# An even slot plan for the attention and GLA steps woven into the gate products, with four orders of work moved

**Profiler page.** One profiled execution on the slowest core, in us unless ns is written; L12 is line 12 of the kernel. 1 busy time (PEld: TensorE's weight loads), 2 busy tenths in 40 slices (PEclk: granted clock), 3 DMA queues, 4 the chain that ended last, 5 costly groups with the idle time before them and its releaser, 6 DMA issues.

```text
span 2898.4 us, 51546 instructions
## 1 busy us (share of the span) xinstructions
PE 2792.8 (96%) x20490; PEld 2654.8 (92%) x20490; DVE 1990.5 (69%) x3171; ACT 1164.4 (40%) x1908; POOL 80.7 (3%) x55
## 2 busy tenths in 40 slices
PE   6999999999899999999999999999899999999996
PEld 6999999999899999999777887877799999999996
DVE  6799777777788777777777777787543333555555
ACT  5333333344354333344566566565420000343331
POOL 0122000000000000000000000000000000000001
PEclk9999999999999999999999999999999999999998
DMA  3455333435344343433656665565553333555564
GB/s 120 133 182 189 128 129 118 133 125 202 113 133 134 126 130 120 130 122 126 190 176 180 181 188 173 163 195 162 183 169 114 116 115 125 177 179 190 182 192 142
DMA packets 227619, 441.00 MB, mean 152 GB/s; under 512 B 24272, under 2 KB 135120, under 8 KB 226528
## 3 DMA queue, kind: packets, MB, share of 16 engines
q1 hardware_dynamic: 227424, 438.31, 47.4%
HBM read 358.10 MB, written 80.67 MB: 151 GB/s over the span
## 4 chain that ended last, share of the span: by engine, by line
PE 38%; issue 6%; DVE 4%; DMA 2%; ACT 2%; POOL 0%; SPq 0%; POOLq 0%; ACTq 0%; DVEq 0%
PE bank L1734 31%; PE bank L1931 1%; PE bank L1892 1%; DVE w_lo L1185 1%; PE bank L1951 1%; PE bank L1875 1%; PE bank L1956 1%; PE bank L1958 1%; DMA ring<-o_scratch 1%; DVE s L1452 1%; PE bank L1862 1%; ACT w_hi L839 1%; PE bank L1910 0%; DMA ring<-m_scratch 0%; DVE bl L1562 0%
## 5 line engine op out<-in xcount | busy, mean ns | idle before, releaser
L1756 PE MATMUL bank<-th,w_hi 128*128 128x272 f32 x2400 | 699.1, 291 | 14.5 <-DVE w_lo L1206 7.8
L1756 PE MATMUL bank<-tl,w_hi 128*128 128x272 f32 x2400 | 694.1, 289 | 0.0
L1756 PE MATMUL bank<-th,w_lo 128*128 128x272 f32 x2400 | 693.6, 289 | 0.0
L839 ACT ACTIVATE w_hi<-w_raw 128x1024 fp32r<-128x1024 f32 x256 | 270.7, 1058 | 677.6 <-PE bank L1734 638.8
L1185 DVE TENSOR_TENSOR w_lo<-w_raw,w_hi 128x1024 fp32r<-128x1024 f32 x256 | 313.2, 1223 | 250.9 <-ACT w_hi L839 250.5
L1756 PEld LDWEIGHTS bank<-th,w_hi 128*128 128x128 f32 x2400 | 452.7, 189 | 19.8 <-DVE w_lo L1206 10.8
L1756 PEld LDWEIGHTS bank<-tl,w_hi 128*128 128x128 f32 x2400 | 452.8, 189 | 1.0 <-issue 1.0
L1756 PEld LDWEIGHTS bank<-th,w_lo 128*128 128x128 f32 x2400 | 452.3, 188 | 0.0
L862 ACT ACTIVATE w_hi<-w_more 128x1024 fp32r<-128x1024 f32 x240 | 254.6, 1061 | 475.5 <-DVE w_more L1225 255.2
L1206 DVE TENSOR_TENSOR w_lo<-w_more,w_hi 128x1024 fp32r<-128x1024 f32 x240 | 301.4, 1256 | 125.3 <-ACT w_hi L862 123.0
L1734 PE MATMUL bank<-uh,w_hi 128*128 128x272 f32 x1024 | 316.0, 309 | 11.3 <-DVE w_lo L1185 6.4
(11 more groups left out here) (205 smaller groups left out, 4999.7 us busy)
## 6 DMA issues: line engine op xcount, KB each, us to landing
w_raw<-in_w_tiles SPq DMA_DIRECT2D x376, 512.0 KB, 4.0
w_more<-in_w_tiles SPq DMA_DIRECT2D x120, 512.0 KB, 3.3
p_scratch<-stage SPq DMA_DIRECT2D x44, 544.0 KB, 3.0
gate<-gate_scratch SPq DMA_DIRECT2D x32, 544.0 KB, 4.0
gl<-p_scratch SPq DMA_DIRECT2D x24, 512.0 KB, 5.2
gate_scratch<-stage SPq DMA_DIRECT2D x16, 544.0 KB, 3.0
gate_scratch<-stage SPq DMA_DIRECT2D x64, 136.0 KB, 4.0
o_scratch<-ob SPq DMA_DIRECT2D x16, 512.0 KB, 5.2
```

The source lines that it names most:

```text
L839: act.activation(w_hi[:, h], w_raw[:, h], ACT.Copy).then_inc(s_whi, 1)
L1756: ins = pe.matmul(out[:, 0:GAW], wt[:, k], ut[:, k], start=start and k == 0 and i == 0, stop=stop and k == HK - 1 and i == 2, skip_group_c ...
```

**Starting point.**

| | before |
|---|---|
| median of 3 runs (lowest to highest) | 2899.14 us (2898.61 to 2900.14) |
| profiled execution, its own time | 2900.14 us |
| its span in the trace | 2898.4 us |
| TensorE (PE) busy | 2792.8 us, 96% |
| VectorE (DVE) busy | 1990.5 us, 69% |
| ScalarE (ACT) busy | 1164.4 us, 40% |
| mean granted TensorE clock | 0.992 |

**Reference program.**

```python
u = rms_norm(h, norm_pre)
qa, ka, va, za, qg, kg, vg, zg, lr, ga, gg = split_cols(u @ w_in)
oa = attn(qa, ka, va, sinks)                 # banded window of 128, 16 heads, 4 key heads, ALiBi
y_a = (oa * silu(za)) @ w_branch_attn
log_a = log_sigmoid(lr @ w_forget_up + b_forget) / 16
og, new_state = gla_mix(qg, kg, vg, log_a, state)   # per chunk of 64 tokens:
#   o = scores @ v + (q * exp(b)) @ s0
#   s1 = exp(b_end) * s0 + (k * exp(b_end - b)).T @ v
y_g = (rms_norm(og, gla_norm) * silu(zg)) @ w_branch_gla
merged = sigmoid(ga + b_a) * y_a + sigmoid(gg + b_g) * y_g
h = h + rms_norm(merged @ w_out, norm_post)
```

**Change tried.** Iterations 0 to 7 get 28 slots each (7 units) instead of 21, 21, 32, 32, 32, 32, 27, 27; the last one keeps 20 slots, and 12 slots without steps still follow. `JOINED` and `LONG` are other lists. VectorE's bias and minimum of the scores runs one unit in each of steps 0 to 7 instead of two in each of steps 0, 2, 4, 6. The product with the state of the second chunk comes ahead of the next head's state products, with the counts that wait on it changed accordingly. The store of the last projection pair is issued ahead of the loads of the decay constants, the mask and the first forget block. TensorE's wait for the last taken projection sums stands ahead of the first gate products instead of behind their first slot.

```diff
--- before.py
+++ after.py
@@ -61,9 +61,9 @@
 MASKED = -1e30
 ALONE = 3
 
-SLOTS = (21, 21, 32, 32, 32, 32, 27, 27, 20)
-JOINED = (21, 25, 24, 14, 16, 18)
-LONG = (3, 6, 17, 18, 19, 20)
+PER_IT = 7
+JOINED = (21, 25, 14, 16, 24, 4, 6, 18)
+LONG = (3, 6)
 SW = 2 * P + 1
 
 
@@ -426,9 +426,10 @@
 
         def sequence(attend):
 
-            for it in range(N_IT):
-                attend(it, sum(SLOTS[:it]), SLOTS[it])
-            attend(None, sum(SLOTS), SUBS * UNITS - sum(SLOTS))
+            for it in range(N_IT - 1):
+                attend(it, PER_IT * it, PER_IT)
+            attend(N_IT - 1, PER_IT * (N_IT - 1), UNITS - ALONE - PER_IT * (N_IT - 1))
+            attend(None, UNITS - ALONE, ALONE)
 
         block = ctx.enter_context(nc.Block())
 
@@ -618,11 +619,11 @@
             sp.wait_ge(s_plo, MIX_Q)
             load_w(PASS_GATE, 1, ROW_LATE)
             load_w(PASS_GATE + 1, 0, ROW_LATE + 1)
+            store_mix(MIX - 1)
             sp.wait_ge(s_mp, MIX_Q)
             for dst, src in ((decay_raw[0:CHUNK], decay_c[0:CHUNK, 0:512]), (decay_raw[CHUNK:P], decay_c[CHUNK:P, 512:1024]), (mask[:], mask_c.rearrange("p (l t) -> p l t", l=7))):
                 sp.dma_start(dst, src).then_inc(s_bc, 16)
             load_forget(0)
-            store_mix(MIX - 1)
 
             def store_caches():
                 recent = SEQ - WINDOW
@@ -657,13 +658,13 @@
             def attend(it, first, count):
 
                 nq = DEC if it == N_IT - 1 else P
-                for steps, j in weave(count, it):
-                    unit, h, sub = (first + j) // SUBS, (first + j) // 2 % 2, (first + j) % 2
+                for steps, j in weave(SUBS * count, it):
+                    unit, h, sub = first + j // SUBS, j // 2 % 2, j % 2
                     for p, turn in TURNS:
-                        if first + j == turn - 10:
+                        if SUBS * first + j == turn - 10:
                             remake(p, range(0, XA_SLOTS))
-                        if first + j in (turn - 2, turn - 1):
-                            i = XA_SLOTS + 2 * (first + j - turn + 2)
+                        if SUBS * first + j in (turn - 2, turn - 1):
+                            i = XA_SLOTS + 2 * (SUBS * first + j - turn + 2)
                             remake(p, range(i, i + 2))
                     if sub == 0:
                         load_w(PASS_GATE + unit + 1 + h, 1 - h, row_of(PASS_GATE + unit + 1 + h))
@@ -1010,7 +1011,7 @@
                     act.activation(kt_tok[0:nq, hh], bank[2][0:nq, 0:GLA_DK], ACT.Copy).then_inc(s_tev, 1)
                 if s in (20, 22):
                     pair = (s - 20) // 2
-                    act.wait_ge(s_o, 8 * it + ((2, 4), (5, 8))[nch - 1][pair])
+                    act.wait_ge(s_o, 8 * it + 2 * nch * (pair + 1))
                     ps = bank[(3, 0)[pair]][0:nq, :].rearrange("p (i v) -> p i v", i=2)
                     for i in range(2):
                         hh = 2 * pair + i
@@ -1069,7 +1070,7 @@
                     if sub == 0 and h == 0 and unit > 0:
                         gate_tanh(unit - 1, (unit - 1) % N_LATE)
                     for p, turn in TURNS:
-                        i = 2 * (first + j - turn + 3)
+                        i = 2 * (SUBS * first + j - turn + 3)
                         if i in (0, 2):
                             remake(p, range(i, i + 2), N_LATE * p - 1)
                         elif i in (6, 8):
@@ -1444,7 +1445,8 @@
                     dve.scalar_tensor_tensor(out=zs[:, :, 0:nq], in0=th[:, :, 0:nq], scalar=1.0, in1=src,
                                              op0=ALU.add, op1=ALU.mult).then_inc(done, 1)
 
-                for u in ((s, s + 1) if s in (0, 2, 4, 6) else ()):
+                if s < 8:
+                    u = s
                     h0 = head0(u)
                     dve.wait_ge(s_sc, 8 * it + u + 1)
                     ge(dve, s_ep, 8 * it + u - 1)
@@ -1522,7 +1524,7 @@
                     for c in range(nch):
                         if c == 1:
                             dve.wait_ge(s_su, 8 * it + 2 * hh + 1)
-                            dve.wait_ge(s_o, 8 * it + max(1, 2 * hh))
+                            dve.wait_ge(s_o, 8 * it + 2 * hh + 1)
                         dve.scalar_tensor_tensor(
                             out=st[:, 1 - c, hh], in0=st[:, c, hh], scalar=ebend[:, hh, c:c + 1],
                             in1=bank[(5, 1)[c]][:, 0:GLA_DV],
@@ -1826,6 +1828,7 @@
 
 
             pe.wait_ge(s_labs, len(FORGET))
+            pe.wait_ge(s_post, 6 * MIX)
 
             def turn_gla(it, nq, nch):
                 pe.wait_ge(s_t1, it + 1)
@@ -1933,6 +1936,11 @@
 
                     pe.wait_ge(s_tev, N_T * it + (10, 12, 13, 14)[hh])
                     pe.transpose(bank[2][0:nq, 0:GLA_DK], kend[:, hh % 2, 0:nch].rearrange("p c t -> p (c t)"), ident[:]).then_inc(s_pt, 1)
+                if s in (18, 19, 20, 21) and nch == 2:
+                    hh = s - 18
+                    dst = bank[(3, 0)[hh // 2]][:, :].rearrange("p (i v) -> p i v", i=2)[:, hh % 2]
+                    pe.wait_ge(s_su, 8 * it + 2 * hh + 1)
+                    pe.matmul(dst[CHUNK:P], qb[:, hh, 1], st[:, 1, hh], start=False, stop=True, skip_group_check=True).then_inc(s_o, 1)
                 if s in (17, 18, 19, 20):
                     hh = s - 17
                     v = slice(hh * GLA_DV, (hh + 1) * GLA_DV)
@@ -1956,18 +1964,13 @@
                     pe.matmul(dst[0:nq], gsc[0:nq, hh, 0:nch].rearrange("p c t -> p (c t)"), vg[0:nq, v],
                               start=hh % 2 == 0, stop=False, skip_group_check=True)
                     pe.matmul(dst[0:CHUNK], qb[:, hh, 0], st[:, 0, hh], start=False, stop=True, skip_group_check=True).then_inc(s_o, 1)
-                if s in (18, 19, 20, 21) and nch == 2:
-                    hh = s - 18
-                    dst = bank[(3, 0)[hh // 2]][:, :].rearrange("p (i v) -> p i v", i=2)[:, hh % 2]
-                    pe.wait_ge(s_su, 8 * it + 2 * hh + 1)
-                    pe.matmul(dst[CHUNK:P], qb[:, hh, 1], st[:, 1, hh], start=False, stop=True, skip_group_check=True).then_inc(s_o, 1)
                 if s == 0 and it > 0:
                     turn_gla(it - 1, P, 2)
 
             def attend(it, first, count):
                 kts, nch, nq = shape_of(it)
-                for steps, j in weave(count, it):
-                    unit, h, sub = (first + j) // SUBS, (first + j) // 2 % 2, (first + j) % 2
+                for steps, j in weave(SUBS * count, it):
+                    unit, h, sub = first + j // SUBS, j // 2 % 2, j % 2
                     start = (it, j) == (0, 0)
                     if not start:
                         for s in steps:
@@ -1977,14 +1980,13 @@
                     if sub == 0:
                         pe.wait_ge(s_wlo, 2 * (PASS_GATE + unit) + h + 1)
                     for p, turn in TURNS:
-                        i = first + j - turn
+                        i = SUBS * first + j - turn
                         if 0 <= i < SUBS:
                             pe.wait_ge(s_ulo, NX + X_AGAIN * (p - 1) + 2 * i + 2)
                     if (h, sub) == (0, 0):
                         ge(pe, s_gz, unit - 1)
                     products(bank[6 + unit % 2], h, uh0, ul0, GAW, s_mg, h == 0, h == 1, range(sub * HK // 2, sub * HK // 2 + HK // 2))
                     if start:
-                        pe.wait_ge(s_post, 6 * MIX)
                         for s in steps:
                             step(s, it, nq, kts, nch)
 
```

**Effect.** Run time went up by 0.91%.

The changed kernel took 2925.35 us (2923.77 to 2926.93) against 2898.88 us before: 26.5 us more, a ratio of 1.0091 (95% interval 1.0074 to 1.0108). Slower, as forecast, but by three and a half times the 7.5 us that were forecast, and outside the range.

A forecast was written before the change was run, and what follows sets the result against it. TensorE was taken to set the time between the last projection and the branch products, with VectorE keeping pace slot by slot. Terms +6, +1.5, +1, 0 and -1 us summed to +7.5 us, 2906.6 us; expected 2906.5 us, between 2897 and 2918.

The forecast's parts named there:

- The order of state products: Iterations 0 to 7, TensorE: the other order of the products with the states was counted as 0 us.
- The turns: Token-group turns at slots 64 and 128 now meet dense steps (softmax, decayed products): 3 us more for each, +6 us.
- The early wait for the last sums: Before the gate products: TensorE waits ahead of its first twelve products, not behind them, so their time is lost, +1.5 us.
- The earlier store: At the start of the woven stage: issuing the last projection store earlier was counted as 0 us.
- One score pair a step: VectorE's score steps: one pair a step instead of two makes the second ready a slot later, +1 us in all.
- Relief in iterations 0 and 1: First two iterations: roomier with the slots moved there, so a gain, -1 us.

**Why the prediction had the right direction and the wrong size.**

The main cause of the measured 26.5 us is the order of the state products, about 15 us of it, which was counted as 0. Two float32 products, one writing output partitions 0 to 63 and the other 64 to 127, ran side by side on TensorE while they were neighbours in its program (starts 10 ns apart or less); with two other products between them each ran alone, in as long a time as both together before (0.57 and 0.58 against 0.58 us), and the step took 2.41 instead of 1.84 us. Three such steps in each of eight iterations at about 0.58 us are 13.9 us. With only this order put back the kernel took 2911.13 us (ratio to before 1.0038 instead of 1.0091), and with the order of the change kept but the two products made neighbours again 2912.36 us (1.0040). The Trainium skill, "TensorEngine Tiling (Array Packing)", section "Tiling Modes", says that tiles of the array run independently and that different tiles can do matmuls in parallel; the trace agrees, with two starts at 1988.55 us for halves of 64 columns. The direction of the prediction rested on other terms, the turns above all, which did hold; the largest part of the loss stood in its sum as nothing.

- **The order of state products: 0.** The prediction put the other order of these products at nothing, without a reason. This step failed outright: the moved product adds no wait of TensorE, and still its place decides whether it costs 0.58 us or nothing.
- **The turns: +6 us.** The prediction held that two of the three turns meet denser steps, where VectorE falls behind, at an estimated 3 us each. The mechanism held, the term was half of what it should be. A turn rebuilds sixteen token tiles on VectorE (four in 1.74 us, so 7.0 us in all; the 8.0 us of the prediction add up durations that overlap). With the rebuilds left out, the changed kernel took 2901.41 us, so they cost it 24 us; in the kernel before they cost 12.5 us, read from its iterations with and without a turn. The difference is 12 us, nearly all of it at the two turns that were named: 6.9 us in iteration 2 and 4.7 us in iteration 4, against 0.8 us in iteration 6. Two things were missed. The stops stand at the woven steps as well as at the token tiles: in iteration 2 VectorE waits 0.90 us for ScalarE and makes four token tiles (1.74 us) ahead of a score pair, and TensorE, which waits for that pair, stops for 3.39 us until 1566.01 us; in iteration 4 TensorE waits 6.5 us in two stops for the operands of decayed products. And the granted clock fell to half at most stops of this length: it was 0.50 from 1564.4 to 1571.1 us, so gate matmuls followed each other at 0.23 instead of 0.125 us. In the woven stage after, five of the seven stops of 2.7 to 3.6 us had a piece of 3.3 to 6.7 us at 0.50, the lower of the two levels (1.2 GHz), in them or just behind; before there were two such pieces, of 3.4 us each from 1517.2 and 2080.4 us, behind stops of 2.4 and 3.5 us.
- **The early wait for the last sums: +1.5 us.** The prediction counted that TensorE's first twelve products no longer fill part of the time that it waits. That came out as counted: it stood 2.73 us ahead of them instead of 1.18 us behind them, 1.55 us more. What was missed is the clock: the twelve ran at 0.50 and took 2.85 us (1390.84 to 1393.69 us) instead of 1.5, so what follows them began 2.9 us later than before, at 1393.69 instead of 1390.81 us.
- **The earlier store: 0.** Wrong. Issuing the store of the last projection pair earlier put the load of the first forget block behind a wait for the last tanh, so ScalarE stopped 3.4 us for that block in step 1, the high weight half it had to make next came late, VectorE waited 4.3 us for it, and TensorE 3.4 us, again with a piece at half clock. Putting back both the store and the early wait gave 2920.23 us (1.0065), with 4.8 us less in the two places concerned, and ScalarE's wait for that block was gone; what each of the two is worth alone was not run.
- **One score pair a step: +1 us.** VectorE's bias and minimum for one score pair in each step, instead of two in every second step, was estimated too small: with two pairs again the kernel took 2919.14 us (1.0068), about 6.7 us less, and an iteration without a turn 75.86 instead of 76.81 us. The second pair's minimum comes a slot later and TensorE stops 0.6 to 0.75 us for it in each iteration of the even plan.
- **Relief in iterations 0 and 1: -1 us.** More slots in the first two iterations were right in sign for one of them. At equal slots (each slot of difference counted as 1.55 us, a slot without a step) iteration 1 gained 2.2 us, and with the order of the products put back 1.9 us more, so 4.1 us. Iteration 0 lost 4.0 us; with the store and the early wait put back it still took 76.61 us, 2.0 us above the kernel before at equal slots; the order of the products takes 1.7 us of that, so little or no relief shows there.

The slot plan alone put back gave 2914.57 us (1.0047). The four single gains, 0.53% for the order of the products, 0.44% for the slot plan, 0.26% for the start and 0.23% for the score pairs, add up to 1.46%, more than the 0.91% of the whole. Part of that is shown: in the plan of before the single score pairs cost nothing in an iteration without a turn (83.56 us, 1.66 us above the kernel before, which the order of the products accounts for), so putting the plan back also takes away their price there. How much of the rest is overlap and how much the interval of each ratio (0.15 to 0.17% to either side) stays open.

**What to carry to other kernels.**

Where an engine is busy nearly all the time, compare the length of the same step in both timelines before reading waits: a move that adds no wait can still part two small matmuls that ran side by side, so keep products that fill different halves of the output partitions next to each other. Work that comes in lumps (here sixteen tiles at a turn) belongs where the woven steps are light, and its price is the stop of the bottleneck engine plus what the clock loses behind it. A load that the next stage needs early must not be queued behind a store that waits for the last stage's end.

**What the runs showed of the hardware that was not expected.**

Two float32 products with 64 output columns each, on different halves, took about 0.58 us less as neighbours than apart, whichever came first. The granted clock fell to 0.50 for 3.3 to 6.7 us at single stops of TensorE of 2.7 to 3.6 us, though it was busy 79.03 of the 86.39 us of such an iteration. Not every stop did this: two, of 2.9 us before 1753.71 us and of 3.3 us before 2105.43 us, left it at 1.00, as did those of 0.6 to 0.75 us in iterations 1, 3, 5 and 7, while in the kernel before a stop of 2.4 us (before 1516.70 us) was followed by 3.4 us at 0.50.
